# Cache pages asked for in another order and through other queues in a two-layer decoder step

**Trace summary.** How to read it: one execution, slowest core, us unless ns; L and a number is a source line. 1 busy time by engine, 2 the same in 40 slices (tenths; PEclk the granted TensorE clock), 3 DMA queues, 4 the chain that set the end, 5 groups by cost and what they waited for, 6 DMA issues and landing times.

```text
span 2228.0 us, 28339 instructions
## 1 busy us (share of the span) xinstructions
PE 1990.2 (89%) x10392; PEld 1574.6 (71%) x10392; DVE 1373.7 (62%) x1799; ACT 925.2 (42%) x1230; POOL 115.3 (5%) x154
## 2 busy tenths in 40 slices
PE   5998767788999997999997788899999999999994
PEld 3655533478998745787774456788888888888883
DVE  4422576427774323567874234588888888888884
ACT  0112000100000101467663431477777777777772
POOL 0000000000001000000000000011110011111001
PEclk9997555689999996899997888799999999999997
DMA  7423103043556602333345953399999999999992
GB/s 272 156 90 80 21 6 118 1 132 114 188 145 179 227 0 105 121 114 118 127 138 209 344 212 132 138 334 344 351 358 358 359 343 342 339 349 352 359 365 95
DMA packets 194741, 453.18 MB, mean 203 GB/s; under 512 B 11819, under 2 KB 77479, under 8 KB 193354
## 3 DMA queue, kind: packets, MB, share of 16 engines
q1 hardware_dynamic: 187186, 414.64, 52.8%
q0 software_dynamic: 7456, 37.24, 5.2%
HBM read 439.04 MB, written 21.27 MB: 207 GB/s over the span
## 4 chain that ended last, share of the span: by engine, by line
PE 72%; DVE 7%; issue 2%; DMA 2%; ACT 2%; SPq 2%; POOLq 0%; DVEq 0%; POOL 0%; ACTq 0%
PE bank L2486 66%; PE bank L2489 7%; SPq L2355 1%; ACT arena L2982 1%; DMA ring<-in_cache_nsa 1%; DMA arena<-in_cache_nsa 1%; DVE arena L1656 1%; DVE uT L2745 0%; DVE arena L2880 0%; DMA ring<-scr_y,mem_all 0%; SPq L2449 0%; ACT ring L2982 0%; ACT L2982 0%; DVE rtmp L2738 0%; DVE arena L1814 0%
## 5 line engine op out<-in xcount | busy, mean ns | idle before, releaser
L2486 PE MATMUL bank<-arena_r 128*128 128x448 f32 (+2 forms) x3296 | 813.1, 361 | 19.3 <-DVE uT_r L648 11.3
L2486 PEld LDWEIGHTS bank<-arena_r 128*128 128x128 f32 x3296 | 607.4, 189 | 95.6 <-issue 15.4
L1941 DVE TENSOR_TENSOR ring_r<-ring,arena_r 128x1792 fp32r<-128x1792 f32 (+1 forms) x216 | 443.6, 2087 | 48.0 <-ACT arena_r L2982 46.6
L2982 ACT ACTIVATE arena_r<-ring 128x1792 fp32r<-128x1792 f32 (+1 forms) x216 | 370.1, 1726 | 164.7 <-PE bank L2486 133.9
L2486 PE MATMUL bank<-arena 128*128 128x256 f32 (+17 forms) x1594 | 309.6, 382 | 45.4 <-DVE arena L2866 24.9
L2982 ACT ACTIVATE arena<-bank 64x256 f32<-64x256 f32 (+10 forms) x398 | 170.3, 438 | 422.3 <-PE bank L2486 240.3
L2486 PEld LDWEIGHTS bank<-arena 128*128 128x128 f32 (+11 forms) x1594 | 205.4, 189 | 119.4 <-issue 64.2
L2486 PE MATMUL bank<-ring_r,arena_r 128*128 128x448 f32 (+1 forms) x840 | 246.1, 374 | 0.0
L2982 ACT ACT_TABLE_LOAD x57 | 73.1, 1283 | 300.4 <-DVE rtmp L2738 144.5
L2489 PE MATMUL bank<-consts_sb,arena 128*128 128x128 f32 (+6 forms) x760 | 132.2, 308 | 68.3 <-DMA arena<-in_cache_nsa 11.9
L2489 PEld LDWEIGHTS bank<-consts_sb,arena 128*128 128x128 f32 (+6 forms) x760 | 93.2, 153 | 118.6 <-issue 37.2
(11 more groups left out here) (352 smaller groups left out, 1833.3 us busy)
## 6 DMA issues: line engine op xcount, KB each, us to landing
ring<-in_w_moe_gu SPq DMA_DIRECT2D x144, 896.0 KB, 7.0
ring<-in_w_moe_d SPq DMA_DIRECT2D x60, 1024.0 KB, 6.5
ring<-in_cache_nsa SPq DMA_DIRECT2D x176, 256.0 KB, 4.5
arena<-in_w_moe_gu SPq DMA_DIRECT2D x48, 896.0 KB, 6.0
ring<-in_w_ffn_gu SPq DMA_DIRECT2D x22, 1024.0 KB, 7.5
arena<-in_cache_nsa SPq DMA_DIRECT2D x80, 256.0 KB, 5.8
ring<-in_w_in_a SPq DMA_DIRECT2D x8, 1536.0 KB, 7.7
arena<-in_w_moe_d SPq DMA_DIRECT2D x12, 1024.0 KB, 6.4
```

Of the source, the lines that this page charges most:

```text
L1941: V.tensor_tensor(unit_low(c), unit_slot(c), unit_high(c), ALU.subtract).then_inc(S("m_sp"), 1)
L2486: return nc.tensor.matmul(out, lhsT, rhs, start=first, stop=last, **kw_)
L2982: return nc.scalar.activation(out, in_, fn, **kw_)
```

**Starting point.**

| what | value |
| --- | --- |
| median of three runs | 2236.64 us (2236.28 to 2237.88) |
| the profiled execution: its own time | 2229.89 us |
| the profiled execution: its span | 2228.0 us |
| TensorE matmul (PE), busy | 1990.2 us, 89% |
| VectorE (DVE), busy | 1373.7 us, 62% |
| ScalarE (ACT), busy | 925.2 us, 42% |
| GpSimd (POOL), busy | 115.3 us, 5% |
| DMA over the span | 453.18 MB, mean 203 GB/s |
| 858 to 871 us: TensorE busy, granted clock, DMA share | 1.67 us, 0.64, 0.90 |
| 1195 to 1233 us: the same | 28.43 us, 0.85, 0.60 |
| 1233 to 1310 us: the same | 56.94 us, 0.91, 0.84 |

**Computes.**

```python
def nsa_sample(q, kv, pool, layer, page_table, win_buf, past_len, w_c1, w_c2, pe, slopes):
    def one(args):
        qs, kvs, pages, buf = args
        past = pool[layer, pages].reshape(past_len, 4, N_KV, HEAD_DIM)   # k_cmp, v_cmp, k_slc, v_slc
        ...
        return nsa_sequence(qs, past_len, rows, win, w_c1, w_c2, pe, slopes)

def nsa_sequence(...):
    k_cmp = compress_rows(rows[:, 0], pe[0], w_c1[0], w_c2[0])
    v_cmp = compress_rows(rows[:, 1], pe[1], w_c1[1], w_c2[1])
    ...
        p_c = masked_softmax(s_c, ...)                     # over the compressed rows
        imp = jnp.einsum('tgrn,nj->tgj', p_c, overlap)     # importance of each block of 64 rows
        _, idx = lax.top_k(imp, n_top)                     # 16 blocks
        ...                                                # attention over the chosen blocks
        ...                                                # attention over the last 512 rows (window)
        return jnp.stack([o_c, o_s, o_w], axis=1)
```

**Change tried.** The first eight pages of sample 0 are asked for when the sixth key/value tile is done and the second eight when the ninth is; for this the two page slots change places. The exchange of the importance and of the choice is issued through GpSimd's queue. The windows are issued by SyncE, between the last rows of the samples.

```diff
--- before.py
+++ after.py
@@ -506,7 +506,7 @@
         mem_end = place()
 
         top[0] = b_work
-        gat = ring[:, 0:RING:2, :].rearrange("p s (l d) -> p s l d", l=8)
+        gat = tuple(ring[:, s, :].rearrange("p (l d) -> p l d", l=8) for s in (2, 0))
         sc = area(P, 3, 2, TP)
         pT = area(P, 2, 4, P)
         cmpt = area(P, 2, 2, NQ, 16)
@@ -551,7 +551,7 @@
         def past_row(b, l):
 
             if b % 3 == 0:
-                return ring[:, 2 * (l // 8), 512 * (l % 8):512 * (l % 8) + 512]
+                return gat[l // 8][:, l % 8, :]
             return gsl[:, b % 3 - 1, l, :]
 
         winb = (area(P, 4, 512), uT.rearrange("p k n -> p (k n)")[:, 0:2048].rearrange("p (r d) -> p r d", r=4))
@@ -577,7 +577,7 @@
         def past_rows(b, c):
 
             if b % 3 == 0:
-                return ring[:, 2 * (c // 2), 2048 * (c % 2):2048 * (c % 2) + 2048].rearrange("p (l d) -> p l d", l=4)
+                return gat[c // 2][:, 4 * (c % 2):4 * (c % 2) + 4, :]
             return gsl[:, b % 3 - 1, 4 * c:4 * c + 4, :]
 
         def key_rows(n):
@@ -1518,7 +1518,7 @@
                     pe.wait_ge(S(f"xe{part}"), 4 + t - 1)
                 for n in range(4):
                     a = 256 * kd + P * j
-                    m = tr(bank[t % 2][:, P * n:P * n + P], gat[:, h, 4 * q + n, a:a + P], P)
+                    m = tr(bank[t % 2][:, P * n:P * n + P], gat[h][:, 4 * q + n, a:a + P], P)
                 m.then_inc(S("ct"), 1)
 
             def mul(t):
@@ -2277,17 +2277,9 @@
             load("ld_d12", d12b, I["dist12"])
 
 
-            def window(b):
-                load(f"ld_win{b % 2}", winb[b % 2], I["cache_nsa_win"][0, b].rearrange("(p r) k g d -> p r (k g d)", r=4))
-
-            pool.wait_ge(S("p_oe"), 2 * NQ)
-            pool.wait_ge(S("st_win"), 64)
-            window(0)
-            pool.wait_ge(S("cm"), 2 + STEPS)
-            window(1)
-            for b in range(2, TS):
-                pool.wait_ge(S("pv_mm"), b - 1)
-                window(b)
+            for half in range(2):
+                pass_sums(pool, half)
+                pass_choice(pool, half)
             pool.wait_ge(*done("wob_ev", KT))
             load("ld_wr", wr, I["w_router"][0].rearrange("(k p) e -> p k e", p=P))
             pool.wait_ge(*done("y_at"))
@@ -2331,23 +2323,28 @@
 
             return I["cache_nsa"][0, number].rearrange("r k g d -> r (k g d)")[:, 512 * kinds:512 * kinds + 512]
 
-        def pass_sums(sp, half):
-
-            sp.wait_ge(*done(("imp", "imp1")[half]))
-            sp.dma_start(scr_imp[half].rearrange("g (b j) -> g b j", b=4), imp[:, 4 * half:4 * half + 4, :]).then_inc(S("st_imp"), 16)
-            sp.wait_ge(S("st_imp"), 16 * half + 16)
-            sp.dma_start(imp32, scr_imp[half].rearrange("g (b j) -> (g b) j", b=4)).then_inc(S("ld_imp"), 16)
-
-        def pass_choice(sp, half):
-
-            sp.wait_ge(*done(("sel", "sel1")[half]))
-            sp.dma_start(scr_sel[half].rearrange("c g (b j) -> (g b) c j", b=4),
+        def pass_sums(pool, half):
+
+            pool.wait_ge(*done(("imp", "imp1")[half]))
+            pool.dma_start(scr_imp[half].rearrange("g (b j) -> g b j", b=4), imp[:, 4 * half:4 * half + 4, :]).then_inc(S("st_imp"), 16)
+            pool.wait_ge(S("st_imp"), 16 * half + 16)
+            pool.dma_start(imp32, scr_imp[half].rearrange("g (b j) -> (g b) j", b=4)).then_inc(S("ld_imp"), 16)
+
+        def pass_choice(pool, half):
+
+            pool.wait_ge(*done(("sel", "sel1")[half]))
+            pool.dma_start(scr_sel[half].rearrange("c g (b j) -> (g b) c j", b=4),
                          sel32[:, 0:NBLK].rearrange("p (c j) -> p c j", c=4)).then_inc(S("st_sel"), 16)
-            sp.wait_ge(S("st_sel"), 16 * half + 16)
-            sp.wait_ge(*done("pz0"))
+            pool.wait_ge(S("st_sel"), 16 * half + 16)
+            pool.wait_ge(*done("pz0"))
             for c in range(4):
-                sp.dma_start(sel4[32 * c:32 * c + NQ, 4 * half:4 * half + 4, :].rearrange("p b j -> p (b j)"),
+                pool.dma_start(sel4[32 * c:32 * c + NQ, 4 * half:4 * half + 4, :].rearrange("p b j -> p (b j)"),
                              bc(scr_sel[half, c], 1, GRP)).then_inc(S("ld_sel"), 16)
+
+        def window(sp, b):
+
+            sp.dma_start(winb[b % 2], I["cache_nsa_win"][0, b].rearrange("(p r) k g d -> p r (k g d)", r=4))\
+              .then_inc(S(f"ld_win{b % 2}"), 16)
 
         def past(sp, b):
 
@@ -2439,17 +2436,15 @@
                 load(n)
 
             sp.wait_ge(S("ld_pt"), 16)
-            sp.wait_ge(*done("bkv_mm", 9))
             for b in range(TS):
                 numbers = page_numbers(b)
                 for half in range(2):
                     if b:
                         sp.wait_ge(S("ct"), 4 + 16 * (b - 1) + 8 * half + 8)
+                    else:
+                        sp.wait_ge(*done("bkv_mm", 6 + 3 * half))
                     for l in range(8):
-                        sp.dma_start(gat[:, half, l, :], page_rows(numbers[8 * half + l], 0)).then_inc(S(f"ld_c{half}"), 16)
-                    if b == 6 and half == 0:
-                        pass_sums(sp, 0)
-            pass_choice(sp, 0)
+                        sp.dma_start(gat[half][:, l, :], page_rows(numbers[8 * half + l], 0)).then_inc(S(f"ld_c{half}"), 16)
             numbers = page_numbers(0)
             for half in range(2):
                 sp.wait_ge(S("ct"), 4 + 16 * (TS - 1) + 8 * half + 8)
@@ -2458,13 +2453,17 @@
             sp.wait_ge(S("vv2"), TS + 1)
             sp.wait_ge(S("p_oe"), 2 * NQ)
             past(sp, 1)
-            pass_sums(sp, 1)
+            sp.wait_ge(S("st_win"), 64)
+            window(sp, 0)
             sp.wait_ge(S("cs_mm"), TS)
             past(sp, 2)
-            pass_choice(sp, 1)
-            for b in range(2, TS - 1):
+            sp.wait_ge(S("cm"), 2 + STEPS)
+            window(sp, 1)
+            for b in range(2, TS):
                 sp.wait_ge(S("pv_mm"), b - 1)
-                past(sp, b + 1)
+                window(sp, b)
+                if b + 1 < TS:
+                    past(sp, b + 1)
             sp.wait_ge(S("pv_mm"), TS - 1)
             load(first_late + 1)
             load(first_late + 2)
```

**Predicted.** Neither touched stretch was taken as bound by arithmetic: in both TensorE stands still for cache pages. The sum 10 + 6 - 1.5, about 14.5 us, with none for the clock, gave 2222 us, range 2214 to 2231.

**After the run.** Change in run time: -1.1%.

The changed kernel takes 2209.19 us (median of 4 runs, 2207.05 to 2210.88) where the kernel before takes 2236.46 us beside it (4 runs, 2228.51 to 2237.88): a ratio of 0.9887, 95% interval 0.9864 to 0.991, which is 20 to 30 us. The two traces are 19.1 us apart (spans of 2228.0 and 2208.9 us). The profiled execution of the kernel before took 2229.89 us, some 7 us less than its median, so its trace shows less of a difference than the medians do.

The account below looks back on a forecast made before the run.

Parts of the forecast that it names:

- 1.5 us off for new waits: Sample attention: window 0 landing later and a slower second exchange holding VectorE were to cost 1 to 2 us.
- what sample 3 gains is what the stage gains, about 6 us: Sample attention: sample 3's rows go about 9 us sooner, less some 3 us for a window; transfers then nearly gapless.
- The first stretch: TensorE's idle wait for sample 0's first pages, ahead of the compression: the whole 10 us were expected back.
- none for the clock: Whole sum: no time was added or taken off for TensorE's clock; later steps were to shift along.
- The price of the windows: Sample attention: window 0 waits behind sample 1's 4 MB, landing near 1195 us where TensorE reads it at 1191.84.

**Why the prediction was wrong.**

The forecast was 2222 us, with a range of 2214 to 2231 us; the kernel took 2209.19. It was added up from 10 us for the wait ahead of the compression, 6 us for the rows of sample 3 sent sooner, 1.5 us off for new waits, and nothing for the clock. The direction and both places of change were right, but 14.5 us were expected and 27.3 measured (20 to 30).

**The main cause.** The gain has two causes of about the same size. One is that the exchange of the ranking left SyncE's queue. Through it SyncE had to stand still until VectorE had its sums and its choice, with page requests behind it that needed neither. With the exchange alone moved to GpSimd's queue the kernel took 2217.12 us against 2235.13, 10 to 23 us less. The other is the early request of the first pages: alone it gave 2220.83 us against 2235.78, 12 to 20 us less. With both of these and the windows left on GpSimd's queue the kernel took 2209.25 us, 26.5 us less and as fast as the changed one. That is less than the 18.0 and 15.0 us of the two alone added up. One overlap is seen in the traces: from the first page transposes to the issue of sample 1's rows it is 307.7 us before, 304.3 with the early pages alone, 303.5 with the exchange alone moved, and 304.4 with both. The Trainium skill, page "DMA: Bandwidth & Descriptors", section "Anatomy of one DMA — SWDGE (gpsimd) path", says that a wait on a semaphore happens at the sequencer that issues, before dispatch, while the DMA engines only work off their queues. The traces agree: sample 2's rows, 21.4 us behind sample 1's in the kernel before, go out directly behind them once the exchange alone has left the queue.

**The step that failed: "what sample 3 gains is what the stage gains, about 6 us".** With the 1.5 us taken off for new waits the queues were put at 4.5 us. With exchange and windows moved and the first pages late as before, the kernel took 2220.63 us against 2235.78, 15.2 us less (10 to 18). Their traces are 15.1 us apart. Of that 7.1 us lie in the attention (from the issue of sample 1's rows to that of the output weights) and 4.2 in the compression (from the first page transposes to the issue of sample 1's rows), for which nothing had been counted. The step took the transfers from sample 3 on as nearly gapless in the kernel before. The windows view of the kernel before, 10 us each, has a gap in the middle:

```profile
1238.56:1248.56 10.00, 6.56 (x31) 5.20 (x32) 0.00 (x1) 4.55 (x10) 0.00 (x0) 0.56 1.05 388
1248.56:1258.56 10.00, 9.36 (x107) 5.69 (x106) 4.34 (x8) 4.90 (x9) 0.53 (x1) 1.00 0.60 205
1258.56:1268.56 10.00, 8.49 (x100) 4.88 (x98) 2.33 (x4) 5.12 (x11) 0.53 (x1) 1.00 1.04 379
```

The DMA share drops to 0.60 while TensorE catches up with sample 3: sample 5's rows wait for sample 2's values, which TensorE computes only behind its wait for sample 3's rows. With the early pages alone it was 0.62 and, 30 us later, once more 0.66. In the windows view of the changed kernel no stretch is like that:

```profile
1226.32:1236.32 10.00, 8.99 (x88) 5.75 (x90) 1.58 (x3) 6.34 (x13) 0.00 (x0) 0.92 0.92 337
1236.32:1246.32 10.00, 8.64 (x88) 5.65 (x81) 3.65 (x7) 7.15 (x14) 0.00 (x0) 1.00 0.94 334
1246.32:1256.32 10.00, 7.48 (x88) 4.28 (x80) 3.45 (x6) 3.19 (x7) 0.00 (x0) 1.00 1.04 396
```

The share stays at 0.91 or above from 1206 to 1276 us. A late start can thus be paid more than once: a long wait is followed by a pause of the transfers, and that by the next wait. How much of the gain this makes is not shown. With the windows back on GpSimd's queue and all else as changed there is such a stretch too, of 0.63, and that kernel is as fast as the changed one.

**A likely second source of the same error: one execution was taken for the kernel.** In the one trace of before the attention took 131.4 us, and 5.3 us come out as its gain, near the forecast. But that execution, 2229.89 us, was 7 us quicker than the median. Two other traces with exchange and windows in their old queues, one with the early pages and one with 7.07 us of work put into TensorE's first wait, show 138.8 and 136.8 us for the same stage, and four with the exchange moved 122.7 to 127.0. The means are 10.7 us apart (135.7 and 125.0). That is three traces against four, of different kernels. That the slower executions of the kernel before lose their time in this stage is inferred from two of these traces, not seen in one of its own, so where the medians' further 8 us lie stays open.

**The first stretch: right in kind, and too small.** The 10.05 us of idle time were expected back, and they came back: 0.23 us is left, and the start moved by 8.9 us, since the stages ahead of it ended 0.9 us later in that execution. But "none for the clock" was wrong. The first 32 matmuls of the compression took 4.04 us instead of 6.83, and from the first page transposes to sample 1's rows it was 304.37 us instead of 307.72. With the early pages alone sample 1's rows went out 12.6 us sooner, and the kernel took 15.0 us less (12 to 20), where 10 were forecast. The early request is not the only way to those 3 us: with exchange and windows moved and the first pages late, the first 32 matmuls took 6.83 us, the clock was back at 0.99 in the stretch of 894 to 896 us, 26 us behind the first page transposes, where in the kernel before it still was 0.50 at 31 us, and the compression took 303.56 us. Why it rose sooner there is open. The two places of the pages are exchanged in that kernel, but so they are with the windows alone moved, where the compression took 307.6 us; and the first transfer of the ranking's exchange is issued only at 1076.77 us.

Whether the idle time is what lowers the clock for the compression's start is not settled. With 16 more multiplications in the wait, 7.07 us of work, the clock stayed high some 9 us longer; but 3.69 us of idle time were left behind them, the clock fell after these, and the first 32 matmuls took 6.83 us as before. In the changed kernel the clock fell in the middle of work, some 4 us behind a stretch in which TensorE was busy 0.87 of 2.00 us, as its windows view shows:

```profile
860.00:862.00 2.00, 0.87 (x5) 0.48 (x6) 1.86 (x7) 1.56 (x7) 2.00 (x5) 1.00 0.96 266
862.00:864.00 2.00, 1.99 (x18) 1.79 (x18) 1.69 (x5) 1.63 (x6) 0.72 (x2) 1.00 0.93 277
864.00:866.00 2.00, 2.00 (x20) 2.00 (x20) 0.44 (x2) 0.23 (x1) 0.00 (x0) 1.00 1.02 409
866.00:868.00 2.00, 2.00 (x13) 2.00 (x12) 0.00 (x0) 0.00 (x0) 0.00 (x0) 0.53 1.04 410
868.00:870.00 2.00, 2.00 (x12) 2.00 (x11) 0.85 (x2) 0.75 (x2) 0.00 (x0) 0.50 1.00 385
...
867.95:883.95 16.00, 16.00 (x78) 15.96 (x78) 3.00 (x10) 1.88 (x5) 1.08 (x2) 0.50 0.24 83
```

What is shown is that the first 4 us of the stage now run ahead of that fall. The Trainium skill, page "TensorE: Matmul & The Clock Gate", section "Part 1: The HAM clock gate", says that the default state is the throttled one and that activity releases it. The kernel with more work in the wait agrees in so far as the clock stayed up with the work; the rows above do not fit it as simply, since TensorE was busy for 2.00 of each 2.00 us when the clock went to 1.2 GHz, and stayed there for 16 us in which it was busy all the time. What it did there was matmuls of two and then of 64 columns each, beside page transposes.

**The price of the windows: right in kind, and no loss in the sum.** It was expected that window 0 would land behind 4 MB of rows and make TensorE wait, and that the exchange would run slower through the other queue. TensorE waited 6.53 us for window 0, the exchange took 5.27 us from store to load instead of 1.20, and TensorE waited 1.75 us for VectorE behind it. Yet with the windows put back on GpSimd's queue and all else as changed the kernel took 2209.25 us, the same time: the wait for window 0 was gone, and a wait of 6.35 us for sample 5's rows had come. With the windows alone moved, the exchange still in SyncE's queue, the kernel lost 5 to 12 us. So the windows' new place gave nothing of the gain that could be measured.

**What to carry to other kernels.**

A queue that issues prefetches should not hold a request that waits for a result: its wait is paid by all requests behind it, needed or not. Before adding one more stream to such a queue, move the waiting request out; here the same windows in the same queue cost 5 to 12 us with the exchange in it, and nothing that could be measured without it. Where buffers come free only as the consumer advances, a late transfer may cost more than its own wait, so look for drops of the DMA share behind it. And take more than one trace before a stage's length goes into a sum.

**What the runs showed that was not expected.**

- In the changed kernel TensorE's granted clock fell from 1.00 to 0.50 near 866 us with the engine busy since 862 us, in matmuls of 2 columns; in the kernel before it was 0.50 from 862 us on, in idle time, and with 7.07 us of work put into that time it fell only after 870 us, as the page transposes began behind 3.69 us of idle time.
- The small exchange of 2.1 KB through GpSimd's queue took 1.81 us from store to load in a quiet stretch and 5.27 us beside the rows' transfers. The Trainium skill, page "DMA: Bandwidth & Descriptors", section "Queues, rings and completion order", says that each DMA engine takes turns between its queues, a packet at a time; a small transfer that is slowed but not held until 4 MB are through agrees with that.
- The kernel before with nothing but those 7.07 us of work added took 2229.32 us against 2235.78, 3 to 9 us less, though nothing was regained in the compression of its trace; why is open.
- One stage with the same code took 131.4 us in one execution and 138.8 us in another kernel's, which differed only ahead of it, with a granted clock of 0.87 and 0.83.
